# A hybrid decoder layer on eight cores: idle products, norms and transposes in another order at the start

**Profile.** One profiled execution on the slowest core, in us unless ns is written; L12 is line 12 of the kernel. 1 busy time (PEld: TensorE's weight loads), 2 busy tenths in 40 slices (PEclk: granted clock), 3 DMA queues, 4 the chain that ended last, 5 costly groups with the idle time before them and its releaser, 6 DMA issues.

```text
span 1087.6 us, 21755 instructions; the slowest of 8 cores (1077.9 to 1087.6 us)
## 1 busy us (share of the span) xinstructions
PE 1001.7 (92%) x7574; PEld 543.2 (50%) x7648; DVE 633.9 (58%) x969; ACT 566.3 (52%) x762; POOL 242.9 (22%) x288
## 2 busy tenths in 40 slices
PE   0489999989899999989999989999999999999998
PEld 0445555434567666766655534444444444444443
DVE  1457434577453233232245669995797649875985
ACT  3367334444799999998944534440354104521430
POOL 1123456523100000240000024440133203320330
PEclk9899999999899999998999989999999999999999
DMA  9956438312011010378500024321142203320316
GB/s 239 291 146 160 78 57 139 52 28 40 2 22 21 17 17 17 94 151 196 156 6 2 1 60 97 77 39 20 39 116 40 39 1 80 77 39 1 78 69 241
DMA packets 35081, 82.75 MB, mean 76 GB/s; under 512 B 19488, under 2 KB 19488, under 8 KB 32544
## 3 DMA queue, kind: packets, MB, share of 16 engines
q1 hardware_dynamic: 29648, 55.13, 17.5%
q0 software_dynamic: 5328, 26.23, 14.8%
HBM read 94.99 MB, written 8.39 MB: 95 GB/s over the span
## 4 chain that ended last, share of the span: by engine, by line
PE 76%; DVE 9%; issue 7%; DMA 4%; ACT 3%; SPq 0%; DVEq 0%; ACTq 0%
PE psum L589 65%; PE psum L758 7%; DVE arena L1217 5%; DMA arena<-w_ada 4%; DVE arena L959 2%; PE psum L612 2%; PE psum L633 1%; PE psum L802 1%; ACT arena L914 1%; ACT arena L855 1%; ACT arena L882 1%; DVE arena L1164 0%; DVE arena L1208 0%; DVE arena L1036 0%; PE psum L700 0%
## 5 line engine op out<-in xcount | busy, mean ns | idle before, releaser
L589 PE MATMUL psum<-arena 128*128 128x512 bf16 (+11 forms) x4566 | 892.6, 343 | 64.0 <-DVE arena L1008 41.7
L589 PEld LDWEIGHTS psum<-arena 128*128 128x128 bf16 (+3 forms) x4640 | 390.5, 99 | 460.7 <-issue 86.5
L914 ACT ACTIVATE arena<-psum 128x1024 bf16<-128x1024 f32 x272 | 252.5, 1075 | 11.4 <-PE psum L589 9.6
L1217 DVE SCALAR_TENSOR_TENSOR arena<-psum,arena 128x1023 f32<-128x1023 f32 (+1 forms) x176 | 224.6, 1280 | 32.7 <-ACT arena L951 22.6
L959 DVE TENSOR_TENSOR arena<-psum,arena 128x1024 f32<-128x1024 f32 (+7 forms) x254 | 174.2, 701 | 111.4 <-PE psum L589 94.6
L583 POOL TENSOR_TENSOR arena<-arena 128x1024 bf16<-128x1024 f32 x44 | 108.0, 2454 | 449.1 <-ACT arena L917 238.8
L951 ACT ACTIVATE arena<-psum,arena 128x1024 f32<-128x1024 f32 x88 | 105.8, 1202 | 84.8 <-PE psum L589 69.9
L758 PEld LDWEIGHTS psum<-arena 128*128 128x128 bf16 x2176 | 98.1, 98 | 53.5 <-issue 18.9
L758 PE MATMUL psum<-arena 128*128 128x65 bf16 x2176 | 112.2, 195 | 10.4 <-DVE arena L959 6.8
L950 ACT ACTIVATE arena<-psum 128x2 f32<-128x2 f32 x44 | 7.5, 171 | 185.0 <-PE psum L589 179.6
L1164 DVE RECIPROCAL arena<-psum 128x4 f32<-128x4 f32 x64 | 11.7, 183 | 149.3 <-PE psum L758 149.2
(11 more groups left out here) (89 smaller groups left out, 389.9 us busy)
## 6 DMA issues: line engine op xcount, KB each, us to landing
arena<-x SPq DMA_DIRECT2D x32, 512.0 KB, 15.7
arena<-w_up POOLq DMA_DIRECT2D x22, 512.0 KB, 5.2
arena<-w_down SPq DMA_DIRECT2D x22, 512.0 KB, 3.7
arena<-w_ada SPq DMA_DIRECT2D x4, 2048.0 KB, 31.3
arena<-w_ada POOLq DMA_DIRECT2D x8, 1024.0 KB, 10.9
out<-arena SPq DMA_DIRECT2D x15, 512.0 KB, 2.7
arena<-w_in POOLq DMA_DIRECT2D x6, 1024.0 KB, 11.3
arena<-w_out SPq DMA_DIRECT2D x8, 512.0 KB, 4.3
```

The source lines that it names most:

```text
L589: return e.matmul(out, lhsT=lhsT, rhs=rhs, start=start, stop=stop)
L914: e.activation(out=pt[n % NPT], in_=psum[:, ((n + 2) % 3) * 1024:((n + 2) % 3) * 1024 + 1024], func=AF.Exp).then_inc(p_sb, 1)
L1217: return e.scalar_tensor_tensor(out=cbuf[:, c_lo:c_hi], in0=src, scalar=cw[:, q_, ch:ch + 1], in1=cbuf[:, c_lo:c_hi], op0=ALU.mult, op1=AL ...
```

**Timings so far.**

| what | value |
|---|---|
| time, median of 3 runs | 1087.88 us (1087.63 to 1089.52) |
| profiled execution, its own time | 1089.18 us |
| span of its slowest core (core 2) | 1087.6 us |
| spans of its 8 cores | 1077.9 to 1087.6 us |
| granted TensorE clock, mean of core 2; of cores 0, 1, 3, 4, 7 | 0.980; 0.989 |
| TensorE busy in the span | 1001.7 us (92%) |
| VectorE, ScalarE, GpSimd busy | 633.9, 566.3, 242.9 us |
| chain that ended last, by engine | PE 76%, DVE 9%, issue 7%, DMA 4%, ACT 3% |

**Computes.**

```python
def hybrid_layer(x, c, w_ada, b_ada, g_mix, w_in, ...):
    mod = (jax.nn.silu(c) @ w_ada + b_ada)[:, None, :]
    sh1, sc1, gt1, sh2, sc2, gt2 = jnp.split(mod, 6, axis=-1)
    hn = rms_norm(x, g_mix) * (1.0 + sc1) + sh1        # x: (8, 2048, 1024)
    proj = hn @ w_in                                   # MoBA q/k/v, FoX q/k/v, forget logits
    mq, mk, mv, fq, fk, fv, f_logit = jnp.split(proj, offs, axis=-1)
    ...                                                # QK-norm, rotary, both attentions
    x = x + gt1 * (o @ w_out)
    hn = rms_norm(x, g_ffn) * (1.0 + sc2) + sh2
    ...                                                # up, causal conv, SwiGLU
    return x + gt2 * ((jax.nn.silu(a) * val) @ w_down)
```

**Modification.** In FRONT, the norms of tiles 4 to 7 go to the places before units 0, 1, 2 and 3 (before: 2, 3, 3 and 4). The transposes of group 1 go from before units 4 and 5 to before units 5 and 6, those of group 2 from 12 and 13 to 13 and 14, those of group 3 from 20 and 21 to 21 and 22; the norms of tiles 8, 9 and 12 move by one place. The 12 idle products after T(0, 1) go, and 10 of the same form now follow the products of W_ada's third piece, behind a wait for mod_sb 1. The rest of the kernel is the same.

```diff
     FRONT = [("N", 0), ("N", 1), ("N", 2), ("N", 3), ("A", 0), ("A", 1), ("T", 0, 0), ("A", 2), ("A", 3), ("T", 0, 1)]
-    BEFORE = {2: [("N", 4)], 3: [("N", 5), ("N", 6)], 4: [("N", 7), ("T", 1, 0)], 5: [("T", 1, 1)],
-              6: [("N", 8)], 8: [("N", 9)], 10: [("N", 10)], 11: [("N", 11)], 12: [("T", 2, 0)], 13: [("T", 2, 1)],
-              14: [("N", 12)], 16: [("N", 13)], 18: [("N", 14)], 19: [("N", 15)], 20: [("T", 3, 0)], 21: [("T", 3, 1)],
+    BEFORE = {0: [("N", 4)], 1: [("N", 5)], 2: [("N", 6)], 3: [("N", 7)], 5: [("T", 1, 0)], 6: [("T", 1, 1)],
+              7: [("N", 8)], 9: [("N", 9)], 10: [("N", 10)], 11: [("N", 11)], 13: [("T", 2, 0)], 14: [("T", 2, 1)],
+              15: [("N", 12)], 16: [("N", 13)], 18: [("N", 14)], 19: [("N", 15)], 21: [("T", 3, 0)], 22: [("T", 3, 1)],
               32: [("FL",)], 35: [("SP",)], 37: [("NG",)], 38: [("CU",)], 40: [("KM",)], 41: [("CD",)]}
...
                 ada(EARLY[pi][0], wada_b[pi % 2], pi).then_inc(ada_ps, 1)
+                if pi == 2:
+
+                    e.wait_ge(mod_sb, 1)
+                    for w in range(10):
+                        mm(pbank(0), scbc3[:, 0, :], scbc[:, 0:512], True, True)
             elif it[0] == "T":
...
                     last.then_inc(tr_ps, 1)
-                if f_ == 1:
-                    for w in range(12):
-                        mm(pbank(0), scbc3[:, 0, :], scbc[:, 0:512], True, True)
             elif it[0] == "U" and it[1] < NU:
```

**Predicted.** TensorE was taken to wait in turn for W_ada, the other engines' norms and its own idle products. A gain of 5.9 us (2.1 included) plus 0.5, less 0.8, gave 5.6 off: 1082.3 us, range 1079.5 to 1086.0.

**Effect.** Faster: a run takes 0.75% less time than it did.

The change makes the kernel faster by 0.75%: the ratio of its time to that of before is 0.9925, with a 95% interval of 0.990 to 0.9951 (8.2 us, between 5.3 and 10.9). The median of its seven runs is 1083.49 us, against 1088.83 us for seven runs of before; in some executions of a kernel the cores of one die run at a lower clock (three of these seven), every ratio here leaves those out, and the other four took 1077.09 to 1083.49 us, median 1081.04.

A forecast was written before the change was run, and what follows sets the result against it.

The forecast's parts named there:

- Where the change acts, and whether it reaches the end: Behind the changed stage the chain of waits is mostly TensorE, so a microsecond won there should reach the end.
- Norms from 55.0 us, the last done at 63.5: Norms of tiles 4 to 7 on ScalarE, about 1.5 us each with unit work between, end at 63.5 instead of 66.59.
- Units (eight products of 128 x 512 each) and transposes in a row, unit 7 done near 73.2, a gain of 5.9 us: After unit 4 at 64.3 us, transposes and units 5 to 7 follow; unit 7 ends near 73.2, before about 79.1.
- the two later waits for norms: Waits of later transposes, about 1 us each, may shrink too: 0.5 us more gain.
- The 0.8 us taken off for late loads and a low clock: An allowance of 0.8 us subtracted from the forecast gain.
- The 2.1 us of the idle products: Without the 12 idle products ahead of it, unit 0 runs from about 54.0 to 55.8 us: 2.1 us off.
- Unit 4 waiting for unit 0's eviction: Unit 4 on TensorE waits for unit 0's eviction, near 62.5 us, and so ends at 64.3.
- Ten products in the wait for W_ada cost nothing: The ten new idle products lie in a TensorE wait for W_ada, at no cost.
- The rival, a halved clock: Idle TensorE runs units 0 to 3 at 432 ns a product, losing up to 7 us: 1089 us; slower given 0.04.

**Why the prediction was right, and which of its steps was not.**

**The main cause.** Four norms (tiles 4 to 7) stood on ScalarE and VectorE behind the evictions of the first units, though their tiles had landed. TensorE's transposes of group 1 waited 3.9 us for the last of them, and ran partly at half clock after that. With only those four norms moved ahead, the time from the cast of W_ada's fourth piece (the last of the early ones) to the last transposes of group 3 fell from 65.3 to 60.4 us, 4.9 of the whole change's 6.8 (58.5 us), and the ratio of times was 0.9941 against the change's 0.9925. The transposes' later places, with norms 8, 9 and 12 moved along, add 1.6 us (58.8 us), and the moved idle products 0.3 us.

**Where the change acts, and whether it reaches the end: right.** The prediction said that behind this stage the chain is mostly TensorE and a microsecond won would last. From the last exponential to the end the cores take 542.35 us before and 542.55 us after.

**Norms from 55.0 us, the last done at 63.5: right.** The first now starts when tile 4 has landed, at 55.5 us on core 3 (54.7 when the 0.8 us by which W_ada landed later there is taken off), and the last scaling ends at 63.8 (63.0), against 66.6 before.

**Units (eight products of 128 x 512 each) and transposes in a row, unit 7 done near 73.2, a gain of 5.9 us: right in its sum.** On core 3 group 1's transposes end at 70.54 us; the 16 products of units 6 and 7, 216 ns each, then end at 74.0 (73.2), 26.8 us after the cast. Before it was 73.93 + 24 x 0.216 = 79.1, 32.7 us after the cast: 5.9 us. What comes later gave 0.9 us more (235.6 - 228.8 = 6.8), where 0.5 was forecast (the two later waits for norms had been 0.54 and 0.68 us before, not about 1 us each). The 0.8 us taken off for late loads and a low clock was not needed: half clock was lost in one place and won back in another, as the table below shows.

**The 2.1 us of the idle products: the step that failed.** The prediction counted them in the 5.9 us: without the products unit 0 runs 2.1 us sooner. It does start sooner, 7.65 us after the cast instead of about 9.7 (56.1 - 46.4, its end at 57.8 less eight products). But TensorE had then been idle for 3.2 us, the granted clock was 0.52 from 54.8 to 58.0, and units 0 to 3 took 8.75 us on core 3, where before they took 62.9 - 56.1 = 6.8 on core 2: 1.95 us given back. The account on the two cores, cast to the end of unit 7:

| term | us |
|---|---|
| unit 0 starts sooner | 2.05 |
| units 0 to 3 slower, at half clock after the 3.2 us idle | -1.95 |
| wait of group 1's transposes for the last norm gone | 3.9 |
| the work behind that wait (units 4 to 7 and two sets of transposes: 79.1 - 66.8 = 12.3, now 74.0 - 63.6 = 10.4), no longer in part at half clock | 1.9 |
| sum | 5.9 |

Two runs show the same. With the idle products moved and the old order the stretch is 235.2 us, 0.2 less than before; with the new order and the products left in place it is 228.85 us, at a ratio of 0.9935 against 0.9925. Up to the last transposes of group 3 these are 65.0 us against 65.3, and 58.8 against the change's 58.5. So the products were worth some 0.3 us and not 2.1. That the sum came out all the same is luck: the table's line above the sum, 1.9 us, stands in for it: the prediction took the start at 73.93 us from the profile of before, and with it, unnamed, the half-clock work behind the wait.

**Unit 4 waiting for unit 0's eviction: not on core 3.** That eviction ended at 62.56 us and unit 4 started at 63.6, held by units 0 to 3 at half clock. On cores 5 and 6, where those units ran at full clock, unit 4 did wait for it (0.46 us on core 5), and the last transposes of group 3 ended 57.7 us after the cast, against 58.7 on cores 1, 3 and 7. So of the 1.95 us only some 1.0 reached the end of this stage.

**Ten products in the wait for W_ada cost nothing: right.** They end at 47.6 us, TensorE is then idle for 1.33 us until the fourth piece is cast. They also let the 16 transposes behind them run in 1.95 us on core 3, where before they took 3.65, but this won nothing: unit 0 waits for evictions that start only when VectorE has made the scale and shift, and these end some 7.4 us after the cast in both.

**The rival, a halved clock: it came, and was small.** It was put at 432 ns a product for all four units, 7 us. On core 3 it held for the 3.2 us from 54.8 to 58.0, in which eight products ran, and cost 1.95 us in these units. The granted clock reads 0.52 there and 1.00 from 62 to 66 us. The Trainium skill, in "TensorE: Matmul & The Clock Gate", section "What's actually happening", names two states, 1.2 and 2.4 GHz, by how busy the array was; the trace agrees on the two levels. Which waits bring the lower one is less plain here: it came after 3.2 and 3.9 us of idling, but two cores of the kernel with the old order and the idle products moved kept full clock behind waits of 3.6 and 3.7 us, and near 126 us of the change it came with no wait in front of it (TensorE busy throughout, granted clock 0.58 from 126 to 130).

**The size of the whole.** 5.6 us was forecast. The stretch gained 7.25 us in the median of the cores, and the time 8.2 us with an interval from 5.3 to 10.9. The metric is the slowest of 8 cores, and a late half-clock stretch decides which that is (below), so nothing can be read from the 0.9 us between the two numbers.

**What to carry to other kernels.**

When engines walk one list in order, look for work whose input has landed but which stands behind an item that waits for another engine. Here ScalarE idled for 4 us behind unit 0; moving four norms into that time won 4.9 us where it acts, because TensorE's wait two steps later shrank from 3.9 to 0.7 us on most cores and the half clock behind it went. Count what a filler on TensorE holds up together with the clock that it keeps: here, on one core, taking 12 idle products away won 2.05 us and lost 1.95. Before calling two changes additive or not, cut the measure right behind where they act. Over the whole way to the attention the norms and the transposes seemed to overlap (6.5 and 3.3 us alone, 6.55 together); up to the last transposes they nearly add (4.9 and 1.4, 6.5 together), and a half-clock stretch of 1.7 us farther on, whose cause is open, made the difference.

**What the runs showed of the hardware.**

**Half clock without a wait.** Between the last transposes and the attention each core ran one to three stretches at half clock, three on every core before (10.2 us in all) and two on most cores when only the norms or only the transposes were moved (6.8 us). One stretch less took some 1.7 us off the way to the attention. The one near 126 to 136 us has no wait of TensorE in front of it in these traces (granted clock 0.58 from 126 to 130 us of the change on core 3, TensorE busy throughout), and its cause is open.

**A late stretch of half clock on some cores.** Towards the end of the attention some cores ran for a while at half clock, the others not. After, core 3 and then core 0 (busy us and instructions of TensorE, its weight loads, VectorE, ScalarE and GpSimd, then granted clock, DMA share and GB/s):

```profile
520.00:525.00 5.00, 3.96 (x44) 2.45 (x43) 0.91 (x3) 4.36 (x6) 0.00 (x0) 0.76 0.97 251
525.00:530.00 5.00, 4.86 (x39) 3.02 (x38) 0.61 (x2) 3.36 (x4) 0.00 (x0) 0.50 1.06 317
530.00:535.00 5.00, 4.75 (x40) 2.59 (x39) 0.61 (x2) 4.03 (x5) 0.00 (x0) 0.50 0.01 1
```

```profile
520.00:525.00 5.00, 4.39 (x69) 2.96 (x66) 0.61 (x2) 4.75 (x7) 0.00 (x0) 1.00 1.07 237
525.00:530.00 5.00, 4.49 (x71) 2.97 (x69) 0.60 (x2) 5.00 (x7) 0.00 (x0) 1.00 0.57 51
```

It costs 5 to 7 us from first to last exponential (263.0 us on core 3, 256.4 on core 0). In the profiled executions 1 of 8 cores had it before and 5 of 8 after, which is why the median of that stretch rose in the table above; with the six kernels of the experiments it was between 1 and 5 of 8. Whether a different start of the kernel makes it likelier is open: it was not tried for by itself. As the slowest core sets the time, it can hide part of a gain at the start.

**The granted clock near the start is not to be trusted.** The ten idle products after the change took 430 ns each (42 products in 5.28 us, of which the 32 small ones took 0.99), while the stretches show a clock of 1.00 (core 3):

```profile
42.33 5.28 PE L589 MATMUL psum<-arena 128*128 128x1 bf16 x42 [2.61 <-DVE arena L1010]
...
45.00:47.00 2.00, 2.00 (x7) 1.00 1.01 193
```

The duration of a known product tells the level: 216 ns further on, twice that here. The Trainium skill warns of this in "TensorE: Matmul & The Clock Gate", section "Seeing it yourself": the clock's records in a trace are not fully reliable. These rows agree.
